# Heads 1 to 7's q and u made token-stationary in split halves, and the beginning reordered, in an eight-core decoder layer

## Chip, cores, metric

One Trainium2 chip, all 8 cores, each running the same program on its own tokens with all the weights. The metric is device microseconds of the slowest core.

## What is computed

One layer of a hybrid decoder on 512 prompt tokens and 8 sample tokens, in float32:

```python
q, k, v, u, vc = split(rmsnorm(h, g_mix) @ w_in)     # five groups of 8 heads x 128
q, k = per-head rmsnorm; u, vc = gelu; vc = layernorm(vc)
o_sb = stick_breaking(q, k, v)        # causal, sample tokens also over a paged cache
o_cm = u * (tril(W_s) vc + b)         # inside chunks of 128 positions
h = h + concat(rmsnorm(o_sb), rmsnorm(o_cm)) @ w_out
h = h + (silu(f @ w_gate) * (f @ w_up)) @ w_down,  f = rmsnorm(h)
h = h + sigmoid(rmsnorm(h) @ w_ple_gate) * (p @ w_ple_proj)
```

## The kernel before

Each core owns 64 prompt tokens and one sample token (MINE = 65), but makes the keys and values of all 513 columns itself. Activations lie feature-major: x is 16 K tiles of 128 features (KT) by 516 columns. The weights stream from HBM in units of 1 MB (128 x 2048) through a ring of slots (plan_ring, LOADS, UNITS); SyncE (SP) issues the loads strictly in the order of UNITS, each behind the release of its slot (release): early in the program there are three slots, so a unit takes the slot of the unit three places ahead of it.

Matrix products are made in one of two ways. **plain** (L1285) multiplies in float32: the weight block is stationary, the own tokens (x_mine, 112 or 129 columns) move, and every matmul is carried out as two passes. **three** (L1249) multiplies in fp32r: both sides are split into a rounded high half and the remainder, and high x high, high x low and low x high are added. The split of a unit is two jobs of 1024 columns: split_high (ScalarE, L648) writes the rounded copy, split_low (VectorE, L902) the remainder. Three job slots (JOB_SLOTS) hold them, so a split waits until the job three back is used (job_used). x itself is split the same way at the start, from eight pieces x_t, and GpSimd writes x_mine.

The stage around the change goes over the heads. Per head: k_job twice (L1266; K for all columns, 8 K tiles x 6 matmuls of 258 columns each), norm_sums and c_tile of the head before, q_tile and u_tile (L1292, L1300; 16 plain matmuls each), and scores of the head before. ScalarE squares k and q and makes rstd; VectorE takes u, makes the arguments of the norm, normalises k and q, takes c and z. In the first heads x_sums (L1256) needs ssq, which VectorE adds up from the eight squared pieces of x. Then come v, the chunk mixing and the paged cache, the output projection, and the feed-forward part, in which the own tokens are already stationary and split weights move in 512 columns (256 in the last product, ple).

Of the kernel before, what the change touches and what calls it, by code (L numbers as in the profile page):

```python
# [23 lines left out]
P = 128  # L24
# [4 lines left out]
HEADS = 8  # L29
# [35 lines left out]
SPLIT = [("k", i) for i in range(HEADS)] + [("v", i) for i in range(V_UNITS)]  # L65
UNITS = [SPLIT[0], ("q", 0), ("u", 0), SPLIT[1]]
for hd in range(1, HEADS):
    UNITS += [SPLIT[hd + 1], ("c", hd - 1), ("q", hd), ("u", hd)]
for j in range(V_UNITS):
    UNITS += SPLIT[HEADS + j + 1:HEADS + j + 2] + [("c", HEADS - 1)] * (j == 0)  # L70
    UNITS += [("oc", i) for i in OC_BETWEEN.get(j, ()) + OC_AFTER.get(j, ())]
# [11 lines left out]
JOBS = 2 * (HEADS + V_UNITS)  # L83
# [15 lines left out]
TAKE_P = {job + 6: a for job, a in P_AT.items()}  # L99

# [39 lines left out]
def release(kind, i):  # L140
# [5 lines left out]
    if kind in ("k", "gate", "up", "down"):  # L146
        return "w_lo_done", 2 * SPLIT.index((kind, i)) + 2
# [7 lines left out]
def plan_ring():  # L155
# [3 lines left out]
    for i, unit in enumerate(UNITS):  # L159
# [9 lines left out]
        if unit in LATE_FROM:  # L169
            j, slots = LATE_FROM[unit]  # L170
            free.extend((EARLY_SLOTS + n, ("job_used", 2 * (HEADS + j + 1))) for n in slots)
# [27 lines left out]
def build(nc, w_units, x_t, x_own, p_t, cache_k, cache_v, page_table, g_mix, g_out, g_ffn, g_ple, g_q, g_k, ln_g,  # L199
          ln_b, w_s_t, b_s, sb_bias, w_s00, b_s0, key_mask, mix_mask, y_t, k_t, v_rows, v_s_t, chunk_v_t):  # L200
    with ExitStack() as ctx:
# [126 lines left out]
        rows = sb("rows", [P, PAGES], I32)  # L328

# [58 lines left out]
        q_wide, u_wide = banks[:, 4, 0:WIDE], banks[:, 4, WIDE:2 * WIDE]  # L388
        q_ps, u_ps = q_wide[:, SPARE:WIDE], u_wide[:, SPARE:WIDE]
        q_sum_wide = banks[:, 7, HALF:HALF + WIDE]  # L390
# [93 lines left out]
        job_used = sem("job_used")  # L484
# [19 lines left out]
        def _(sp):  # L504
# [6 lines left out]
            load_x(sp, 0)  # L511
            sp.dma_start(unit_slot(0)[:, 0:JOB], w_units[0][:, 0:JOB]).then_inc(w_first_in, 16)
            load_x(sp, 2)
            sp.dma_start(unit_slot(0)[:, JOB:], w_units[0][:, JOB:]).then_inc(w_in[LOADS[0].slot], 16)
            load_x(sp, 4)
            load_x(sp, 6)
            for i in range(1, UNITS_AHEAD):
                load_unit(i)
# [3 lines left out]
            load_unit(UNITS_AHEAD)  # L522
# [7 lines left out]
            for i in range(UNITS_AHEAD + 1, len(UNITS)):  # L530
                load_unit(i)
# [105 lines left out]
        def _(act):  # L637
# [28 lines left out]
            for i in range(1, X_PIECES, 2):  # L666
                load_x(act, i)
            act.preload_act_table_set("natural_log_exp_and_others")
            act.wait_ge(gain_in, 16)
            for i in range(X_PIECES):  # L670
                act.wait_ge(x_in[i], 16)
# [3 lines left out]
                if i in (0, 3):  # L675
                    split_high(i // 3)
# [6 lines left out]
            for i in range(4):  # L683
# [3 lines left out]
            for i in range(4, X_PIECES):  # L687
# [8 lines left out]
            def square_k(hd):  # L696
                act.wait_ge(job_used, 2 * hd + 2)
# [29 lines left out]
            def take_v(a):  # L727
                for s in range(SLOT_CHUNKS):
                    if s < SLOT_CHUNKS - 1:
                        act.wait_ge(v_ready, (SLOT_CHUNKS - 1) * a + s + 1)  # L730
                    else:
                        act.wait_ge(job_used, JOBS // 2 + (JOBS // 4) * (a + 1))
# [46 lines left out]
            for hd in range(1, HEADS + 1):  # L779
                square_k(hd - 1)  # L780
                square_q(hd - 1)
                split_high(2 * hd + 2)
                rstd(hd - 1)
                split_high(2 * hd + 3)
# [11 lines left out]
            for j in range(1, V_UNITS):  # L796
                if j == V_UNITS // 2:
                    take_v(0)
                if j < V_UNITS - 1:
                    split_high(2 * (HEADS + j + 1))  # L800
                for step in between[j]:
                    step()
                if j < V_UNITS - 1:
                    split_high(2 * (HEADS + j + 1) + 1)
# [89 lines left out]
        def _(dve):  # L894
# [32 lines left out]

            dve.wait_ge(gain_in, 16)
            for i in range(X_PIECES):
                for k in (2 * i, 2 * i + 1):  # L930
# [4 lines left out]
                if i in (0, 3):  # L935
                    split_low(i // 3)
# [4 lines left out]
            for i in range(1, X_PIECES):  # L941
                if i == 4:
# [33 lines left out]
            def take_u(hd):  # L976
                dve.wait_ge(q_sq_done, hd + 1)
                dve.tensor_tensor(u[:, hd, :], u_ps, r_x[:, own], ALU.mult).then_inc(u_done, 1)
# [142 lines left out]
            for hd in range(1, HEADS + 1):  # L1121
                if 2 <= hd < HEADS:
                    take_z(hd - 2)
                take_u(hd - 1)
                if hd < HEADS:
                    split_low(2 * hd + 2)
                norm_args(hd - 1)
                if hd == HEADS:
                    take_z(hd - 2)
                normalise(hd - 1)  # L1130
                if hd == HEADS:
                    split_low(2 * hd + 2)
# [582 lines left out]
```

## Time and profile before

| | us |
|---|---|
| three runs | 862.84 median (860.78 to 863.42) |
| the profiled execution's own time | 862.74 |
| its span, slowest core (core 4) | 861.0 |
| spans of the eight cores | 848.1 to 861.0 |
| TensorE busy | 820.3 (95%) |
| VectorE, ScalarE busy | 542.9, 430.9 |
| HBM read | 229.97 MB, 268 GB/s over the span |

The span runs from the first to the last instruction of the slowest core; 1.7 us lie around it. PE is TensorE, PEld its weight loads, DVE VectorE, ACT ScalarE, POOL GpSimd. A busy time is the share in which an engine had something in work; which wait ends last is read stage by stage, from the chain of waits and the timeline.

### The profile page before, as it was taken

What the parts mean: (1) busy time and instruction counts of PE and PEld (TensorE: products, weight loads), DVE (VectorE), ACT (ScalarE), POOL (GpSimd) and SP (SyncE); (2) the same over time, 40 slices, a digit from 0 to 9 for tenths busy, and PEclk for the clock granted to TensorE, in tenths of its full rate; (3) what the DMA queues carried; (4) which work ended last, traced back from release to release, by engine and by line L of the source; (5) the groups of instructions that cost most, each with busy time, mean ns of one, the idle gap of its engine ahead of it and who ended that gap; (6) DMA issues with size and microseconds to landing.
All of it is one profiled execution on the core that took longest, in us unless ns stands there. A gap on an engine that the chain in (4) does not pass through costs nothing.

```text
span 861.0 us, 11873 instructions; the slowest of 8 cores (848.1 to 861.0 us)
## 1 busy us (share of the span) xinstructions
PE 820.3 (95%) x4922; PEld 640.0 (74%) x4922; DVE 542.9 (63%) x619; ACT 430.9 (50%) x497; POOL 46.6 (5%) x68
## 2 busy tenths in 40 slices
PE   3979999999999899999999999999999899999798
PEld 3979999999877788999755555565665455555698
DVE  4822211213569844514798999888878687777886
ACT  4621111111433410102787777777777576666784
POOL 4220000000011301100000000000000000000100
PEclk9998999999999999989999999999999899999999
DMA  8674445534343558978999999999999999999991
GB/s 265 211 242 142 188 196 197 197 142 158 142 149 125 178 206 310 319 290 295 290 338 345 344 335 335 344 359 297 340 345 349 321 346 344 350 329 341 343 373 51
DMA packets 36791, 231.82 MB, mean 269 GB/s; under 512 B 5824, under 2 KB 6592, under 8 KB 10496
## 3 DMA queue, kind: packets, MB, share of 16 engines
q1 hardware_dynamic: 33264, 220.00, 73.4%
q0 software_dynamic: 2752, 8.93, 3.2%
q10 hardware_dynamic: 720, 2.12, 0.8%
q8 instruction: 39, 0.64, 0.3%
q14 instruction: 16, 0.13, 0.1%
HBM read 229.97 MB, written 1.07 MB: 268 GB/s over the span
## 4 chain that ended last, share of the span: by engine, by line
PE 73%; DMA 18%; DVE 5%; ACT 2%; SPq 1%; issue 1%; POOL 0%; ACTq 0%; DVEq 0%
PE banks L1253 41%; PE banks L1289 10%; DMA late_ring<-w_units 9%; PE banks L1281 9%; PE banks L1404 7%; DMA ring<-w_units 5%; PE banks L1247 2%; DMA x_raw<-x_t 2%; DVE splits L907 2%; DMA pages<-cache_k,rows 1%; ACT splits L658 1%; DVE w_lo_late L907 1%; PE banks L1477 1%; PE banks L1538 1%; SPq L529 1%
## 5 line engine op out<-in xcount | busy, mean ns | idle before, releaser
L907 DVE TENSOR_TENSOR splits<-late_ring,splits 128x1024 fp32r<-128x1024 f32 x138 | 167.2, 1225 | 36.7 <-ACT splits L658 33.8
L658 ACT ACTIVATE splits<-late_ring 128x1024 fp32r<-128x1024 f32 x138 | 144.1, 1057 | 65.3 <-PE banks L1253 50.0
L1253 PE MATMUL banks<-splits,f_hi 128*65 128x512 f32 x472 | 147.8, 394 | 0.0
L658 ACT ACTIVATE splits<-ring 128x1024 fp32r<-128x1024 f32 x76 | 79.2, 1053 | 66.0 <-PE banks L1253 50.8
L907 DVE TENSOR_TENSOR splits<-ring,splits 128x1024 fp32r<-128x1024 f32 x76 | 92.4, 1227 | 28.2 <-ACT splits L658 27.6
L1281 PE MATMUL banks<-x_hi,splits 128*128 128x258 f32 x512 | 88.8, 292 | 14.1 <-DVE splits L907 11.2
L1289 PE MATMUL banks<-x_mine,ring 128*128 128x112 f32 (+1 forms) x768 | 91.4, 280 | 6.4 <-DMA ring<-w_units 5.8
L1253 PEld LDWEIGHTS banks<-splits,f_hi 128*65 128x65 f32 x472 | 63.3, 136 | 42.8
L1289 PEld LDWEIGHTS banks<-x_mine,ring 128*128 128x128 f32 x768 | 89.9, 197 | 6.9 <-DMA ring<-w_units 4.9
L1253 PE MATMUL banks<-splits,f_lo 128*65 128x512 f32 x236 | 92.8, 393 | 0.0
L1281 PEld LDWEIGHTS banks<-x_hi,splits 128*128 128x128 f32 x512 | 74.2, 197 | 14.2 <-issue 14.2
L1253 PE MATMUL banks<-splits,x_hi 128*128 128x512 f32 x256 | 82.0, 401 | 0.0
L1253 PE MATMUL banks<-splits,hidden_hi 128*65 128x512 f32 x232 | 74.4, 403 | 5.5 <-DVE hidden L1187 3.0
L907 DVE TENSOR_TENSOR w_lo_late<-late_ring,w_hi_late 128x1024 fp32r<-128x1024 f32 x56 | 67.7, 1223 | 16.4 <-ACT w_hi_late L658 15.3
L658 ACT ACTIVATE w_hi_late<-late_ring 128x1024 fp32r<-128x1024 f32 x56 | 58.2, 1056 | 19.8 <-PE banks L1253 11.3
L1253 PEld LDWEIGHTS banks<-splits,x_hi 128*128 128x128 f32 x256 | 47.2, 188 | 10.4 <-issue 0.5
L1253 PEld LDWEIGHTS banks<-splits,hidden_hi 128*65 128x65 f32 x232 | 31.5, 138 | 30.3 <-DVE splits L907 9.3
L1281 PE MATMUL banks<-x_lo,splits 128*128 128x258 f32 x256 | 52.9, 289 | 0.0
L983 DVE SCALAR_TENSOR_TENSOR z<-banks,bias,m_key 128x256 f32<-128x256 f32 x8 | 3.9, 484 | 76.1 <-PE banks L1320 76.0
L1253 PE MATMUL banks<-splits,x_lo 128*128 128x512 f32 x128 | 50.4, 394 | 0.0
L1253 PEld LDWEIGHTS banks<-splits,f_lo 128*65 128x65 f32 x236 | 32.0, 135 | 22.5
L1253 PE MATMUL banks<-splits,hidden_lo 128*65 128x512 f32 x116 | 46.5, 401 | 0.0
(241 smaller groups left out, 1208.2 us busy)
## 6 DMA issues: line engine op xcount, KB each, us to landing
late_ring<-w_units SPq DMA_DIRECT2D x106, 1024.0 KB, 18.9
ring<-w_units SPq DMA_DIRECT2D x86, 1024.0 KB, 11.8
middle_ring<-w_units SPq DMA_DIRECT2D x9, 1024.0 KB, 14.3
x_raw<-x_t SPq DMA_DIRECT2D x4, 516.0 KB, 14.2
brief_hi<-w_units SPq DMA_DIRECT2D x2, 1024.0 KB, 9.6
brief_lo<-w_units SPq DMA_DIRECT2D x2, 1024.0 KB, 11.1
x_raw<-x_t ACTq DMA_DIRECT2D x3, 516.0 KB, 12.7
ring<-w_units SPq DMA_DIRECT2D x2, 512.0 KB, 11.2
```

Of the source, the lines that this page charges most:

```text
L529: sp.dma_start(dst, src).then_inc(consts_in, 16)
L658: act.activation(w_high(job), src, ACT.Copy).then_inc(w_hi_done, 1)
L907: dve.tensor_tensor(w_low(job), src, w_high(job), ALU.subtract)\
L983: dve.scalar_tensor_tensor(out=z[:, :, hd, :], in0=z_ps.rearrange("p (c n) -> p c n", n=OWN), scalar=bias[:, hd:hd + 1], in1=m_key[:, :, : ...
L1247: return pe.matmul(dst, ones[:, :], src, start=first, stop=last)
L1253: mm = pe.matmul(acc, s, m, start=first and n == 0, stop=last and n == 2, **kw)
L1281: mm = pe.matmul(k_ps(hd)[:, a, :], w, x[:, k, a * HALF:(a + 1) * HALF], start=k == 0 and n == 0, stop=k == KT - 1 and n == 2)
L1289: mm = pe.matmul(acc, block_of(n, k), moving(k), start=k == 0, stop=k == KT - 1)
L1404: mm = pe.matmul(acc, block_of(n, t % 2 * HEADS + hd), wide(moving, hd), start=hd == 0, stop=hd == HEADS - 1)
L1477: mm = pe.matmul(av_ps[:, hd * OWN:(hd + 1) * OWN], v_tok[:, c, hd * P:(hd + 1) * P], z[:, c, hd, :], start=c == 0, stop=c == SLOT_CHUNKS - 1)
L1538: mm = pe.matmul(proj_ps(a)[:, t % 4, :], block_of(n, t % 8 * 2 + k), wide(p_wide, k), start=k == 0, stop=k == 1)
```

## The change

q and u of heads 1 to 7 join the split units: SPLIT now holds k, q and u of each head, six jobs per head. own_rows multiplies with x_hi or x_lo of the 65 own tokens stationary and 128 columns of split weights moving, and gives 65 rows by 128 columns in PSUM; ScalarE copies the rows of q and u (take_rows, qu_rows), and turn_rows turns both back with two transposes into the places q_ps and u_ps from which the rest goes on. c stays plain. Head 0's q and u stay plain too, but are made in pieces between the K tiles of head 0 (first_head), u in another PSUM bank. SP issues all of x, in the order of use, between the first weights; ScalarE issues none of it. UNITS is reordered so that a head's q, u, the c of the head before and the next k follow each other.

TensorE in the first head; banks<-x_hi,splits and banks<-x_lo,splits with 128x258 are K (L1281 before, L1335 now), banks<-x_mine,ring is q and u. Before, the end of K, q and u of head 0, and K of head 1:

```order
L1281 MATMUL banks<-x_hi,splits 128x258 x4
L1281 MATMUL banks<-x_lo,splits 128x258 x2
L1281 MATMUL banks<-x_hi,splits 128x258 x2
L1289 MATMUL banks<-x_mine,ring 128x112 x32
L1281 MATMUL banks<-x_hi,splits 128x258 x2
L1281 MATMUL banks<-x_lo,splits 128x258 x2
```

and now, from K tile 7 on:

```order
L1335 MATMUL banks<-x_hi,splits 128x258 x4
L1335 MATMUL banks<-x_lo,splits 128x258 x2
L1335 MATMUL banks<-x_hi,splits 128x258 x2
L1342 MATMUL banks<-x_mine,ring 128x112 x16
L1335 MATMUL banks<-x_hi,splits 128x258 x2
L1335 MATMUL banks<-x_lo,splits 128x258 x2
L1335 MATMUL banks<-x_hi,splits 128x258 x4
L1335 MATMUL banks<-x_lo,splits 128x258 x2
L1335 MATMUL banks<-x_hi,splits 128x258 x2
L1342 MATMUL banks<-x_mine,ring 128x112 x4
L1335 MATMUL banks<-x_hi,splits 128x258 x2
```

Half of q and of u now stand after K tile 7, the rest as four matmuls (two K tiles of q, two of u) after each two K tiles.

ScalarE in a steady head; splits<-ring is split_high, norm is rstd, k_sq and q_sq the squares. Before:

```order
L700 ACTIVATE k_sq<-banks 128x516
L704 ACTIVATE q_sq<-banks 128x65
L658 ACTIVATE splits<-ring 128x1024
L708 ACTIVATE norm<-norm 128x581
L709 ACTIVATE norm<-norm 128x581
L658 ACTIVATE splits<-ring 128x1024
```

and now:

```order
L790 ACTIVATE qu_rows<-banks 65x256
L667 ACTIVATE splits<-ring 128x1024
L712 ACTIVATE q_sq<-banks 128x65
L667 ACTIVATE splits<-ring 128x1024
L716 ACTIVATE norm<-norm 128x581
L717 ACTIVATE norm<-norm 128x581
L708 ACTIVATE k_sq<-banks 128x516
L667 ACTIVATE splits<-ring 128x1024 x4
```

Two splits a head became six, and the copy of the rows (qu_rows) stands behind four of them.

SP at the start; x_raw and x_last are the pieces of x, ring<-w_units a weight unit or half of one. Before (ScalarE issued the other four pieces of x):

```order
L369 DMA x_raw<-x_t 128x1032
L512 DMA ring<-w_units 128x1024
L369 DMA x_raw<-x_t 128x1032
L514 DMA ring<-w_units 128x1024
L369 DMA x_raw<-x_t 128x1032 x2
L509 DMA ring<-w_units 128x2048 x3
L521 DMA gain_q<-g_q 128x1
```

and now:

```order
L520 DMA ring<-w_units 128x1024
L375 DMA x_raw<-x_t 128x1032 x4
L518 DMA ring<-w_units 128x2048 x2
L525 DMA ring<-w_units 128x1024
L375 DMA x_raw<-x_t 128x1032 x3
L375 DMA x_last<-x_t 128x1032
L518 DMA ring<-w_units 128x2048
L531 DMA gain_q<-g_q 128x1
```

All of x is issued by SP, and units 1 and 2 (q and u of head 0) stand ahead of the second half of unit 0 and of x's second half.

```diff
-SPLIT = [("k", i) for i in range(HEADS)] + [("v", i) for i in range(V_UNITS)]
-UNITS = [SPLIT[0], ("q", 0), ("u", 0), SPLIT[1]]
-for hd in range(1, HEADS):
-    UNITS += [SPLIT[hd + 1], ("c", hd - 1), ("q", hd), ("u", hd)]
+SPLIT = [("k", 0)] + [(kind, i) for i in range(1, HEADS) for kind in "kqu"] + [("v", i) for i in range(V_UNITS)]
+UNITS = [("k", 0), ("q", 0), ("u", 0), ("k", 1), ("q", 1), ("c", 0), ("u", 1), ("k", 2)]
+for hd in range(2, HEADS):
+    UNITS += [("q", hd), ("u", hd), ("c", hd - 1), ("k", hd + 1) if hd < HEADS - 1 else ("v", 0)]
...
-    if kind in ("k", "gate", "up", "down"):
+    if kind in ("k", "gate", "up", "down") or (kind in ("q", "u") and i):
         return "w_lo_done", 2 * SPLIT.index((kind, i)) + 2
...
+            load_unit(1)
+            load_unit(2)
             sp.dma_start(unit_slot(0)[:, JOB:], w_units[0][:, JOB:]).then_inc(w_in[LOADS[0].slot], 16)
-            load_x(sp, 4)
-            load_x(sp, 6)
-            for i in range(1, UNITS_AHEAD):
-                load_unit(i)
+            for i in range(X_PIECES // 2, X_PIECES):
+                load_x(sp, i)
+            load_unit(3)
...
+            def take_rows(hd):
+                act.wait_ge(job_used, job_of("u", hd, 1) + 1)
+                act.activation(qu_rows[0:MINE, :], qu_tok_ps, ACT.Copy).then_inc(qu_taken, 1)
+            for hd in range(1, HEADS):
+                split_high(job_of("q", hd, 0))
+                if hd > 1:
+                    square_q(hd - 1)
+                split_high(job_of("q", hd, 1))
+                rstd(hd - 1)
+                square_k(hd)
+                for job in range(job_of("u", hd, 0), job_of("u", hd, 0) + 4):
+                    split_high(job)
+                take_rows(hd)
...
             for i in range(1, X_PIECES):
-                if i == 4:
+                if i == 1:
                     split_low(2)
                     split_low(3)
...
-                    if (hd, part, b) == (1, 1, 2):
+                    if (hd, part, b) == (1, 1, 3):
                         x_sums()
...
+            def own_rows(kind, hd):
+                cols = slice(0, P) if kind == "q" else slice(P, 2 * P)
+                if kind == "q":
+                    pe.wait_ge(q_done, hd)
+                    pe.wait_ge(u_done, hd)
+                for part in range(2):
+                    job = job_of(kind, hd, part)
+                    pe.wait_ge(w_lo_done, job + 1)
+                    for b in range(BLOCKS // 2):
+                        k = part * BLOCKS // 2 + b
+                        block = slice(b * P, (b + 1) * P)
+                        mm = three(qu_tok_ps[:, cols], (x_hi[:, k, own], x_lo[:, k, own],
+                                                        w_high(job)[:, block], w_low(job)[:, block]), k == 0, k == KT - 1)
+                    mm.then_inc(job_used, 1)
+            def turn_rows(hd):
+                pe.wait_ge(qu_taken, hd)
+                pe.transpose(q_ps, qu_rows[0:MINE, 0:P], ident[0:MINE, 0:MINE])
+                pe.transpose(u_ps, qu_rows[0:MINE, P:2 * P], ident[0:MINE, 0:MINE]).then_inc(u_ready, 1)
...
-            for hd in range(HEADS):
+            first_head()
+            for hd in range(1, HEADS):
                 k_job(hd, 0)
                 if hd == 1:
                     k_job(hd, 1)
-                if hd:
-                    norm_sums(hd - 1)
-                    c_tile(hd - 1)
-                if hd != 1:
-                    k_job(hd, 1)
-                q_tile(hd)
-                u_tile(hd)
-                if hd == HEADS - 1:
-                    norm_sums(hd)
-                if hd:
-                    scores(hd - 1)
+                norm_sums(hd - 1)
+                if hd == 1:
+                    c_tile(0)
+                else:
+                    k_job(hd, 1)
+                own_rows("q", hd)
+                if hd > 1:
+                    c_tile(hd - 1)
+                own_rows("u", hd)
+                scores(hd - 1)
+                turn_rows(hd)
+            norm_sums(HEADS - 1)
             c_tile(HEADS - 1)
```

VectorE's loop follows ScalarE's order (split_low for each split_high, take_c of the head before between the last two). Diff lines of first_head and of VectorE's loop are left out; the rows above show what they come to.

## Rows read from the trace of the kernel before

**Rows 1.** Core 4: window, us, busy PE PEld DVE ACT POOL, PEclk, DMA, GB/s
```profile
64.32:67.00 2.68, 2.68 (x12) 2.68 (x13) 0.00 (x0) 0.00 (x0) 0.00 (x0) 0.50 0.96 303
...
72.00:217.00 145.00, 144.64 (x1229) 143.82 (x1228) 32.31 (x59) 24.10 (x37) 3.25 (x6) 1.00 0.45 173
420.00:800.00 380.00, 374.05 (x1667) 221.31 (x1665) 318.29 (x281) 279.66 (x285) 0.00 (x0) 0.99 0.99 338
```

**Rows 2.** Timeline of the beginning: start, us, instruction, count [idle before <-releaser]
```profile
21.11 4.71 DVE L932 SCALAR_TENSOR_TENSOR x_lo<-x_raw,gain_mix,x_hi 128x516 fp32r<-128x516 f32 x6 [1.70 <-ACT x_hi L673]
...
22.06 0.48 PE L1281 MATMUL banks<-x_hi,splits 128*128 128x258 f32 x2 [2.85 <-DVE x_lo L932]
...
32.59 2.00 ACT L658 ACTIVATE splits<-ring 128x1024 fp32r<-128x1024 f32 x2 [3.37 <-DMA ring<-w_units]
...
36.03 3.76 DVE L946 TENSOR_TENSOR x_raw<-x_raw 128x1032 f32<-128x1032 f32 x3
...
36.49 0.48 PE L1281 MATMUL banks<-x_hi,splits 128*128 128x258 f32 x2
...
43.78 1.03 PE L1247 MATMUL banks<-ssq,ones 128*128 128x258 f32 x4
...
45.46 0.49 PE L1281 MATMUL banks<-x_hi,splits 128*128 128x258 f32 x2
...
64.32 6.66 PE L1289 MATMUL banks<-x_mine,ring 128*128 128x112 f32 x32 [4.76 <-DMA ring<-w_units]
```

**Rows 3.** DMA of 0 to 60 us, 40 slices of 1.5 us: bytes moved
```profile
GB/s 0 139 350 252 285 316 281 266 249 266 322 317 330 342 301 344 360 377 306 247 62 11 0 44 295 365 190 147 56 202 335 323 350 311 240 284 388 104 0 60
```

**Rows 4.** DMA issues of 60 to 240 us: count, KB each, median us to landing
```profile
ring<-w_units SPq DMA_DIRECT2D x27, 1024.0 KB, 5.9
```

**Rows 5.** Chain of waits, one head in the steady stage: start, us, what
```profile
71.83 5.83 PE banks L1281 x48
77.66 1.08 PE banks L1247 x6
78.74 3.59 PE banks L1289 x32
82.33 5.76 PE banks L1281 x48
88.09 7.13 PE banks L1289 x64
95.22 0.85 PE banks L1320 x8
```

**Rows 6.** Chain of waits, end of the heads
```profile
216.46 0.36 issue
216.82 1.33 PE banks L1247 x6
...
218.18 0.70 DVE norm L960
...
219.57 3.84 PE banks L1289 x32
```

**Rows 7.** Chain of waits later: matmuls on a stationary of 65 columns, and four transposes
```profile
400.01 0.18 PE banks L1501 x4
...
449.29 22.13 PE banks L1253 x96
471.42 0.25 PE banks L1526 x4
...
839.51 11.27 PE banks L1253 x96
```

**Rows 8.** Groups of 75 to 216 us, ScalarE, VectorE: count, busy us, mean ns, idle before
```profile
L658 ACT ACTIVATE splits<-ring 128x1024 fp32r<-128x1024 f32 x11 | 11.5, 1045 | 0.0
...
L700 ACT ACTIVATE k_sq<-banks 128x516 f32<-128x516 f32 x6 | 3.6, 601 | 36.7 <-PE banks L1281 36.7
...
L907 DVE TENSOR_TENSOR splits<-ring,splits 128x1024 fp32r<-128x1024 f32 x11 | 13.4, 1215 | 0.0
```

More of the change, by code:

```diff
@@ L82 @@
 SPLIT += [unit for unit in UNITS if unit[0] in ("gate", "up", "down", "ple")]
-JOBS = 2 * (HEADS + V_UNITS)
+JOBS = V_JOB + 2 * V_UNITS
 PLE_JOBS = 2 * KT
@@ L99, with job_of @@
 TAKE_P = {job + 6: a for job, a in P_AT.items()}
+def job_of(kind, i, part):
+    return 2 * SPLIT.index((kind, i)) + part
 def source_of(job):
@@ L170, in plan_ring @@
             j, slots = LATE_FROM[unit]
-            free.extend((EARLY_SLOTS + n, ("job_used", 2 * (HEADS + j + 1))) for n in slots)
+            free.extend((EARLY_SLOTS + n, ("job_used", V_JOB + 2 * (j + 1))) for n in slots)
         if unit == ("oc", OC_LAST - 1):
@@ L328, in build @@
         rows = sb("rows", [P, PAGES], I32)
+        qu_rows = sb("qu_rows", [P, 2 * P])
         banks = ctx.enter_context(nc.psum_tensor("banks", [P, 8, 512], F32))
@@ L529, in _ @@
                 sp.dma_start(dst, src).then_inc(consts_in, 16)
-            for i in range(UNITS_AHEAD + 1, len(UNITS)):
+            for i in range(UNITS_AHEAD, len(UNITS)):
                 load_unit(i)
@@ L681, in square_x @@
                 act.activation(x_piece(i), x_piece(i), ACT.Square).then_inc(x_sq_done, 1)
-            for i in range(4):
+            for i in range(2):
                 square_x(i)
@@ L686, in _ @@
             split_high(3)
-            for i in range(4, X_PIECES):
+            for i in range(2, X_PIECES):
                 square_x(i)
@@ L1266, in k_job @@
             def k_job(hd, part):
-                job = 2 * hd + part
+                job = job_of("k", hd, part)
                 pe.wait_ge(w_lo_done, job + 1)
@@ L1290, in plain, with first_head, k_piece, piece @@
                 return mm
-            def q_tile(hd):
-                if hd == 0:
-                    pe.wait_ge(x_mine_done, KT)
-                else:
+            def first_head():
+                def k_piece(i):
+                    pe.wait_ge(w_lo_done, i // 4 + 1)
+                    for k in (2 * i, 2 * i + 1):
+                        pe.wait_ge(x_lo_done, k + 1)
+                        cols = slice(k % 8 * P, (k % 8 + 1) * P)
+                        w_h, w_l = w_high(i // 4)[:, cols], w_low(i // 4)[:, cols]
+                        for n, (w, x) in enumerate(((w_h, x_hi), (w_h, x_lo), (w_l, x_hi))):
+                            for a in range(2):
+                                mm = pe.matmul(k_ps(0)[:, a, :], w, x[:, k, a * HALF:(a + 1) * HALF],
+                                               start=k == 0 and n == 0, stop=k == KT - 1 and n == 2)
+                    if i % 4 == 3:
+                        mm.then_inc(job_used, 1)
+                def piece(kind, i, acc):
+                    for k in (2 * i, 2 * i + 1):
+                        mm = pe.matmul(acc, block_of(AT[kind, 0], k), x_mine[:, k, wide_mine], start=k == 0,
+                                       stop=k == KT - 1)
+                    if i == X_PIECES - 1:
+                        mm.then_inc(q_ready if kind == "q" else u_ready, 1)
+                for i in range(4):
+                    k_piece(i)
+                for kind, acc in (("q", q_wide), ("u", u_first_wide)):
+                    after_load(kind, 0)
+                    for i in range(4):
+                        pe.wait_ge(x_mine_done, 2 * i + 2)
+                        piece(kind, i, acc)
+                for i in range(4, X_PIECES):
+                    k_piece(i)
+                    pe.wait_ge(x_mine_done, 2 * i + 2)
+                    piece("q", i, q_wide)
+                    piece("u", i, u_first_wide)
@@ L1418, in v_job @@
                 a, first_k = j // 4, 4 * (j % 4) + 2 * part
-                job = 2 * HEADS + 2 * j + part
+                job = V_JOB + 2 * j + part
                 pe.wait_ge(w_lo_done, job + 1)
@@ L1439, in _ @@
             pe.wait_ge(built, 1)
-            for hd in range(HEADS):
+            first_head()
+            for hd in range(1, HEADS):
                 k_job(hd, 0)
```

90 lines of the change are left out of this document (51 added, 39 removed).

## The prediction

> **What bounds the kernel now.** I read the views from coarse to fine. The table by stage [rows 1] comes first. From 72 to 217 us, where the heads' K, q, u and c are made, TensorE is busy 144.64 of 145 us at a granted clock of 1.00, while the DMA share is 0.45 and ScalarE and VectorE work 24.10 and 32.31 us. That stage is TensorE's alone, so a TensorE instruction saved there is time saved, and the other two engines have room. From 420 to 800 the DMA share is 0.99: there the weights stream at 338 GB/s.
>
> The timeline of the beginning [rows 2] shows three losses ahead of 72 us: TensorE pauses 2.85 us for x_lo at 22.06, reaches K of head 1 only at 36.49, and waits 4.76 us at 64.32 for u of head 1 (by the plan of the ring its slot comes from K of head 2). Behind that idle wait the granted clock is 0.50, 1.2 GHz of its two levels [rows 1], and the 32 passes of u take 6.66 us, where two tiles in the steady heads take 7.13 us [rows 5], 3.57 each: the wait costs another 3.1 us by the clock.
>
> The chain of waits [rows 5] gives one head, all TensorE: 5.83 (half of K) + 1.08 (norm sums) + 3.59 (c) + 5.76 (other half) + 7.13 (q and u) + 0.85 (scores) = 24.24 us. At 71.83 K of head 2 starts. At 219.57 c of head 7 starts, behind a gap of 3.11 us since 216.46 in which the norm sums, the scores of head 6 and VectorE's steps lie [rows 6].
>
> **The change, part 1: q and u of heads 1 to 7.** Removed per head: 64 plain passes, 7.13 us. Added: 16 weight tiles x 3 products x 2 = 96 matmuls of 128 moving columns on a stationary of 65. No row of the trace has fp32r with fewer than 256 moving columns, so the price is bounded by its neighbours [rows 7], all with a stationary of 65 columns. 96 matmuls with 512 columns took 22.13 us (0.2305 each), with 256 columns 11.27 (0.1174); four of one column, which show little but load and issue, 0.18 (0.045). The line through the first two falls by 0.0566 for 128 columns and gives 0.0608, above the floor of 0.045. I take 0.0608, as the line's nearest point is 256: 96 x 0.0608 = 5.84 us per head. Ends kept for the range and the rivals: 0.045 below (4.3 us), 0.1174 (11.27) and 0.2305 (22.13) above.
>
> The Trainium skill, "TensorE: Matmul & The Clock Gate", section "Back-to-back issue gap", speaks against the change: it gives about 81 ns for each 128-column pair of load and matmul in a sustained stream and 131 ns at 512. At 81 ns the head would pay 7.78 us and the sum below would end near 860; its 131 ns is not what this trace shows at 512 columns (230 ns), so I leave it as a rival.
>
> Turning back adds two transposes; four of that kind take 0.25 us [rows 7], so 0.13 per head. They wait for ScalarE's copy of 65x256, shorter than the 0.60 us of k_sq with 516 columns [rows 8]. The copy is queued behind the four splits of u and of the next K. The last of these may start when u's first half is used, and takes 1.05 us [rows 8]; u's second half is 24 matmuls, 1.46 us. So the copy starts when u ends and lies beside the scores (0.85). Cost zero; without that cover up to 0.6 + 1.05 per head.
>
> The splits of q and u are four more per head: 4 x 1.05 on ScalarE, 4 x 1.215 on VectorE [rows 8]. Both engines then work under 12 us of a 23 us head, and c (3.59) lies between q and u to cover u's splits, so I cost them at nothing. The three job slots let TensorE be two jobs ahead of the split; a job of q lasts 1.46 us and a split takes both engines 2.3, which two such jobs cover. The ring: K of the next head takes the slot of q, free with q's second split. VectorE does that behind the norm sums, which end 5.76 us before K does, and behind its norm step (0.70 [rows 6] and a short second one): 5.76 - 0.95 - 1.215 = 3.6 us before K ends. A unit lands in 5.9 us [rows 4], so 2.3 us after K's end, and its split can begin at 2.9 at the earliest. SP's queue only changes its order there.
>
> Per head: 5.84 + 0.13 - 7.13 = -1.16. For heads 2 to 7, 6 x 1.16 = **7.0 us gained**. At the end the scores of head 6, which lay inside the gap of [rows 6], now stand ahead of the turn: +0.85. Net **-6.1 us** between K of head 2 and c of head 7.
>
> **Part 2: the beginning.** I follow it by bytes. The rate row [rows 3], in slices of 1.5 us, adds up to 2.64 MB at 11.3 us, 5.26 at 20.1, 7.37 at 26.3, 8.42 at 29.8. In the new order (half of K0, four x pieces, q0, u0, K0's other half, four x pieces, K1) those are: half of K0 with x's first half; K0's second half; x complete; K1. So K tiles 0 to 7 are done by 15, half of q and u by 20.5 as they land. K0's second half is split by 20.1 + 1.05 + 1.22 = 22.4, and x's next piece rounded by 24 (0.79 per x_lo [rows 2], and about as much for x_hi ahead of it). Then TensorE has 8 K tiles at 0.73 (5.83 / 8) and half of q and u at 3.57: 9.4 us, to 33.4. The pause ahead of 24 brings the lower clock as at 64.32, whose price was 3.1; I take half of it: 35, against 36.49.
>
> Then the sums of x. Their VectorE chain is two splits of K1 and seven adds (3.76 / 3 = 1.25 each [rows 2]) plus 0.7. All adds now stand behind the splits, three of them stood ahead. K1 lands between 29.8 (the rate) and 32.6 (as now [rows 2], last in its queue both times); splits 3.3; adds 9.5: between 42.6 and 45.4, I take 44. TensorE would be there at 35 + 11 x 0.73 = 43. So here nothing is gained (43.78 now), and VectorE is what is late next.
>
> From there: sums 1.7 (43.78 to 45.46 [rows 2]), 5 K tiles 3.65, norm sums 1.08, c 3.59, q and u 5.84, scores 0.85, turn 0.13 = 16.8, so 60.8. K2's unit takes q1's slot, freed with that unit's second split: behind the norm sums (44 + 1.7 + 3.65 + 1.08 = 50.4), the norm step and the split, near 52.7. It lands 5.9 later, at 58.6; two splits (2.1) and the copy (0.6) end at 61.3. K of head 2 starts at 62: **-9.8 us**. What goes are the waits for c0 and for u of head 1, because the ring now loads q1, c0 and u1 in the slots of q0, u0 and K1, all free near 35, 15 us ahead of their use; the small constants that SP issues first have the time of head 0.
>
> **The sum.** 862.74 (the profiled execution's own time, 0.1 under the median 862.84) - 9.8 - 6.1 = **846.8, say 847**. After c of head 7 everything (v, pages, the late ring) is released by steps that move along, so I carry the gain whole, also into the stage where the weights stream [rows 1]. With the landing of K1 at its two ends and the waits at nothing or double, the beginning gives 7 to 12: 844.6 to 849.6. The price 0.045 instead of 0.0608 would take another 10.6: 834 at the lowest.
>
> **The rivals.**
> 1. *Slower:* the price of a short moving side does not fall with its columns. The one mechanism is fp32r at 128 columns on TensorE, the place own_rows, and it decides from 7 x 96 x d = 15.9, d = 0.024, a price of 0.0845. At 0.1174 the heads cost 6 x 4.27 + 0.85 = +26.5 and the beginning keeps -9.8 + 5.4: 885. At 0.2305: 961. For it: no row below 256 columns. Against: 256 to 512 is nearly proportional, intercept 0.004. Chance 0.15.
> 2. *No change:* load and matmul of a short pair overlap only half: 0.0608 + 0.045 / 2 = 0.083, 7.97 per head; the heads +6.7, the beginning -7.7: 862. Against: the long pairs show no sum of the two. The Trainium skill's 81 ns ("TensorE: Matmul & The Clock Gate", the same section) lies beside this price. Chance 0.05.
> 3. *Half the gain:* the copy or the next K's unit comes late by 1 us per head (a landing over 7 us in place of 5.9), 854; or the beginning gives nothing, since x's sums and K1's landing bind, 857. For it: the sums are already VectorE's. Chance 0.10.
> 4. The forecast: 0.70.
>
> **How the numbers follow.** A measurement of this kernel tells apart about 0.3%, 2.6 us. Faster takes the forecast, rival 3 and the better half of rival 2: 0.80. Same: 0.05. Slower: rival 1, 0.15. The forecast's own range is 838 to 853; the whole one goes on over rivals 3 and 2 to 866. Rival 1 and a little below 838 are left out.
>
> **What would show it.** Right: own_rows' 96 matmuls in some 5.8 us; a head's period near 23.1; K of head 2 at 62 with no wait for the ring; x's sums near 44 with TensorE waiting for ssq; transposes right behind the scores; DMA share 0.99 from 410 on. Wrong: own_rows over 8 us (rival 1 or 2), a wait of the transposes for qu_rows or of K for a split in each head (rival 3), or a stage after 217 us that lengthens by what the heads gave.

## The result, and the profile after

The changed kernel is faster by 1.3%: its time stands to that of the kernel before as 0.9868 (95% interval 0.983 to 0.9906). Run again later, beside three of the experiments, it gave 0.9871 (0.9847 to 0.9894). The profiled execution took 852.71 us, with a span of 850.9 us on core 1, the slowest. The forecast was 847. Comparisons leave disturbed runs out.

On the chain of waits of core 1 the gain lies in three places. K of head 2 starts at 69.83 instead of 71.83 us [rows 5] (2.0 us), from there to c of head 7 it is 141.97 instead of 147.74 us [rows 5, 6] (5.8 us), and from c of head 7 to the end 639.1 instead of 641.4 us (2.3 us). These figures set core 1 beside core 4, the slowest core before. The chain (start, us, what):

```profile
24.89 9.48 DMA ring<-w_units
34.39 1.07 ACT splits L667
35.55 1.85 DVE splits L930 x2
37.83 1.24 DVE x_raw L970
...
46.41 1.24 DVE x_raw L970
47.67 0.71 DVE ssq L971
48.42 2.09 PE banks L1282 x4
50.51 1.50 PE banks L1298 x8
52.01 6.34 PE banks L1314 x30
58.35 1.08 PE banks L1282 x6
59.43 3.59 PE banks L1322 x32
63.01 5.80 PE banks L1288 x96
68.81 0.89 PE banks L1398 x8
69.83 5.83 PE banks L1314 x48
75.65 1.08 PE banks L1282 x6
76.73 5.78 PE banks L1314 x48
82.52 2.92 PE banks L1288 x48
85.44 3.62 PE banks L1322 x32
89.06 2.90 PE banks L1288 x48
91.96 0.89 PE banks L1398 x8
92.97 5.83 PE banks L1314 x48
...
209.17 1.33 PE banks L1282 x6
...
211.80 3.84 PE banks L1322 x32
```

Read it in two parts. From 69.83 on every piece is TensorE's: q and u take 2.92 and 2.90 us, and a head takes 23.14 us (69.83 to 92.97), where it took 24.24 [rows 5]. Ahead of 48.42 the chain is not TensorE's: a landing, the splits of head 1's K, seven adds, the sum of squares. TensorE waits for that sum, as its timeline shows (in brackets the idle time before), and the windows show the clock behind the wait (columns as in [rows 1]):

```profile
48.42 2.09 PE L1282 MATMUL banks<-ssq,ones 128*128 128x258 f32 x4 [3.39 <-DVE ssq L971]
```

```profile
48.42:58.00 9.58, 9.58 (x41) 9.21 (x42) 2.21 (x4) 4.29 (x8) 0.00 (x0) 0.51 0.34 121
...
72.00:217.00 145.00, 143.33 (x1468) 142.00 (x1467) 66.21 (x92) 53.53 (x68) 3.79 (x7) 1.00 0.51 183
420.00:800.00 380.00, 371.27 (x1669) 221.07 (x1668) 318.66 (x285) 280.83 (x293) 2.54 (x4) 0.99 0.99 339
...
core 4: us, PE busy (x) PEld busy (x) DVE busy (x) ACT busy (x) POOL busy (x), PEclk, DMA share, GB/s
45.93:51.60 5.67, 5.67 (x45) 5.56 (x44) 2.09 (x4) 4.18 (x8) 0.00 (x0) 1.00 1.00 311
```

The sums and the 5 K tiles behind them took 9.93 us on core 1 (2.09 + 1.50 + 6.34 in the chain) at a granted clock of 0.51, the lower of its two levels. On core 4, where TensorE did not wait, the same three pieces took 5.51 us in its chain, at 1.00 (the last row above, whose window is a little wider):

```profile
46.07 1.00 PE banks L1282 x4
47.07 0.79 PE banks L1298 x8
47.86 3.72 PE banks L1314 x30
```

The slowest core is not the same one before and after, so here are all eight. The first scores start about 1 us ahead of K of head 2, the last ones lie in the v stage; the waits are TensorE's idle times in the timeline of each core.

| core | before: wait for u of head 1, us | before: first scores | changed: wait for ssq | changed: first scores | last scores, before | changed |
|---|---|---|---|---|---|---|
| 0 | 4.87 | 70.2 | 0 | 61.5 | 228.8 | 214.6 |
| 1 | 3.51 | 66.0 | 3.39 | 68.6 | 224.7 | 221.7 |
| 2 | 3.40 | 64.1 | 2.92 | 65.3 | 222.7 | 218.4 |
| 3 | 4.76 | 70.8 | 0 | 61.5 | 229.5 | 214.5 |
| 4 | 4.76 | 70.8 | 0 | 61.9 | 229.5 | 214.9 |
| 5 | 3.33 | 66.0 | 1.78 | 62.9 | 224.6 | 216.8 |
| 6 | 4.96 | 69.8 | 0 | 61.2 | 228.5 | 215.8 |
| 7 | 3.75 | 66.4 | 0 | 62.5 | 225.1 | 218.2 |
| mean | 4.17 | 68.0 | 1.01 | 63.2 | 226.7 | 216.9 |

Core 4, from whose rows the prediction was made, gained 8.9 us at the first scores. The mean core gained 4.8, and from the slowest to the slowest it is 2.2.

Two more waits have grown, both on every core. Ahead of K tile 8 of head 0 TensorE waits 2.4 to 5.1 us for x_lo (2.85 or less before), until 25.7 to 26.5 us, and behind it the granted clock falls to its lower level on all eight cores (0.50 on core 4 from 26 to 30 us). K of head 1 then starts between 36.7 and 38.6 us, on the mean core at 37.4, where it started at 36.3 before. And ahead of c of head 7, where the scores of head 6 no longer stand, TensorE waits 1.3 us for z; before it was 0.58. Behind that wait the clock stays at 1.00 on six cores and falls to 0.50 on cores 6 and 7, where c takes 5.46 instead of 3.84 us. Core 4; then c of head 7 before (core 4) and now (cores 0 and 6):

```profile
25.75 0.77 PE L1335 MATMUL banks<-x_hi,splits 128*128 128x258 f32 x2 [3.04 <-DVE x_lo L958]
...
37.86 0.48 PE L1314 MATMUL banks<-x_hi,splits 128*128 128x258 f32 x2
```

```profile
219.57 3.84 PE L1289 MATMUL banks<-x_mine,ring 128*128 128x129 f32 x32 [0.58 <-DVE z L983]
...
204.69 3.84 PE L1322 MATMUL banks<-x_mine,ring 128*128 128x129 f32 x32 [1.31 <-DVE z L1007]
...
204.34 5.46 PE L1322 MATMUL banks<-x_mine,ring 128*128 128x129 f32 x32 [1.31 <-DVE z L1007]
```

### The profile page after: what moved, and what is told of

It is laid out like the page before. It is cut to its first block, busy times and chain, and to the rows that moved or that the text cites. A ratio compares the mean times of both kernels' runs of the same rounds, so it can differ in the third digit from the quotient of the medians.

```text
span 850.9 us, 12448 instructions; the slowest of 8 cores (841.9 to 850.9 us)
## 1 busy us (share of the span) xinstructions
PE 813.4 (96%) x5160; PEld 632.8 (74%) x5160; DVE 576.9 (68%) x647; ACT 463.3 (54%) x532; POOL 48.7 (6%) x68
## 4 chain that ended last, share of the span: by engine, by line
PE 69%; DMA 20%; DVE 7%; ACT 2%; issue 1%; SPq 1%; POOL 0%; ACTq 0%; DVEq 0%
PE banks L1288 43%; DMA late_ring<-w_units 13%; PE banks L1314 9%; PE banks L1484 7%; DMA ring<-w_units 6%; PE banks L1322 3%; PE banks L1282 3%; DVE splits L930 2%; ACT splits L667 1%; DMA pages<-cache_k,rows 1%; DVE x_raw L970 1%; DVE w_lo_late L930 1%; PE banks L1559 1%; PE banks L1620 1%; PE banks L1398 1%
## 5 line engine op out<-in xcount | busy, mean ns | idle before, releaser
L930 DVE TENSOR_TENSOR splits<-ring,splits 128x1024 fp32r<-128x1024 f32 x104 | 125.6, 1222 | 87.0 <-ACT splits L667 85.8
L667 ACT ACTIVATE splits<-ring 128x1024 fp32r<-128x1024 f32 x104 | 108.5, 1056 | 132.2 <-PE banks L1288 77.5
L1288 PE MATMUL banks<-splits,x_hi 128*65 128x128 f32 (+1 forms) x704 | 124.6, 289 | 0.0
L1288 PEld LDWEIGHTS banks<-splits,x_hi 128*65 128x65 f32 (+1 forms) x704 | 88.8, 155 | 10.4 <-issue 0.5
L1288 PE MATMUL banks<-splits,x_lo 128*65 128x128 f32 (+1 forms) x352 | 91.8, 286 | 0.0
L1314 PE MATMUL banks<-x_hi,splits 128*128 128x258 f32 x448 | 77.5, 291 | 0.0
L1314 PEld LDWEIGHTS banks<-x_hi,splits 128*128 128x128 f32 x448 | 64.6, 195 | 0.1
L1288 PEld LDWEIGHTS banks<-splits,x_lo 128*65 128x65 f32 (+1 forms) x352 | 54.6, 155 | 5.6
L930 DVE TENSOR_TENSOR w_lo_late<-ring,w_hi_late 128x1024 fp32r<-128x1024 f32 x36 | 43.3, 1221 | 6.3 <-ACT w_hi_late L667 5.9
L1288 PE MATMUL banks<-w_hi_late,f_hi 128*65 128x512 f32 x116 | 45.7, 394 | 0.0
```

The costliest lines, as they stand in the source:

```text
L667: act.activation(w_high(job), src, ACT.Copy).then_inc(w_hi_done, 1)
L930: dve.tensor_tensor(w_low(job), src, w_high(job), ALU.subtract)\
L1288: mm = pe.matmul(acc, s, m, start=first and n == 0, stop=last and n == 2, **kw)
L1314: mm = pe.matmul(k_ps(hd)[:, a, :], w, x[:, k, a * HALF:(a + 1) * HALF], start=k == 0 and n == 0, stop=k == KT - 1 and n == 2)
```

## The experiments

**My theory ahead of them** was this: the heads give their 5.8 us, the new beginning gives up to 9 on cores that don't wait for the sum of squares, and the adds, all moved behind the splits of head 1's K, take it away on others. The rival: one of the two parts gives nothing. As the time is that of the slowest core and changes place from run to run, I also use the mean of the eight spans over the timed runs of a kernel, set against the same mean of the kernel before in the same set of runs.

| kernel | ratio (95%) | mean span to before, us | first / last scores, mean core |
|---|---|---|---|
| heads only | 0.9857 (0.9842 to 0.9873) | -11.8 | 60.5 / 216.4 |
| beginning only | 1.002 (1.0002 to 1.0037) | +2.1 | 70.6 / 229.4 |
| change, old adds | 0.9847 (0.9831 to 0.9863) | -11.5 | 60.8 / 214.6 |
| change, adds in gaps | 0.9849 (0.9834 to 0.9864) | -11.5 | 61.0 / 215.9 |
| ring only | 1.064 (1.0613 to 1.0666) | +55.6 | 75.9 / 285.3 |
| constants later | 0.9863 (0.9841 to 0.9886) | -10.5 | 62.1 / 217.4 |
| turn first | 0.9934 (0.991 to 0.9958) | -5.7 | 64.5 / 221.8 |
| wait filled | 0.989 (0.9867 to 0.9914) | -9.2 | 63.6 / 218.2 |
| change again | 0.9871 (0.9847 to 0.9894) | -10.9 | 62.2 / 216.2 |
| old adds again | 0.987 (0.9848 to 0.9892) | -12.0 | 61.6 / 216.1 |
| heads only, q's split ahead | 0.9835 (0.9812 to 0.9857) | -14.1 | 60.7 / 215.0 |
| old adds, q's split ahead | 0.9838 (0.9815 to 0.9862) | -12.7 | 61.2 / 215.5 |

The first four ran as one set (chip 14 in the record), the next four and the last four as two more (chip 5 both times); each set has its own runs of the kernel before. A difference between sets is weaker evidence than one inside a set.

**1. The two parts apart.** Heads only: the changed kernel with SP's first loads, the beginning of ScalarE and VectorE, and TensorE's head 0 as before, but the ring's new order.

```diff
-                for i in range(4):
-                    k_piece(i)
...
+                plain("q", 0, q_wide, lambda k: x_mine[:, k, wide_mine]).then_inc(q_ready, 1)
+                plain("u", 0, u_wide, lambda k: x_mine[:, k, wide_mine]).then_inc(u_ready, 1)
...
-                if (hd, part, b) == (1, 1, 3):
+                if (hd, part, b) == (1, 1, 2):
```

> Theory (the heads' turn is worth its 5.8 us whatever the beginning does): K of head 2 starts near 72 us as before the change, the six periods behind it last about 23.1 us each, so the time is about 863 - 6 = 857 us, ratio to the kernel before 0.993. Rival A (the heads' part is worth less than it looks, because what TensorE saves there comes back as a wait for the ring): 860 us or more, ratio 0.997 or more. Rival B (the slow cores of the changed kernel lost time in the beginning, so that the heads alone give more than the whole change): 851 us or less, ratio 0.986 or less.

Beginning only: the kernel before with first_head, the new load order and the new order of squares and adds.

```diff
-            for hd in range(HEADS):
+            first_head()
+            for hd in range(1, HEADS):
                 k_job(hd, 0)
...
-                if i == 4:
+                if i == 1:
                     split_low(2)
```

> Theory (on most cores the new beginning brings K of head 2 forward by 4 to 9 us, on the slowest it is used up by TensorE's wait for the sum of squares and the half clock behind it): K of head 2 at 61 to 64 us on the cores without that wait and at 68 to 70 us on those with 2 us or more of it; periods of 24.25 us as before; time about 861 us, ratio 0.997. Rival A (the beginning gives what was forecast on every core): 853 us, ratio 0.989. Rival B (the beginning gives nothing or costs): 863 us or more, ratio 1.000 or more.

My theory fell in both. In the first run it is Rival B that came nearest: the heads alone give the whole gain of the change. In the second Rival B held: the beginning alone costs 2 us, and its first scores come at 68 us or later on every core. In it TensorE waits for the sum of squares and then for u of head 1 as before, here on core 4:

```profile
45.99 1.14 PE L1249 MATMUL banks<-ssq,ones 128*128 128x258 f32 x4 [3.35 <-DVE ssq L949]
67.86 5.39 PE L1289 MATMUL banks<-x_mine,ring 128*128 128x112 f32 x32 [4.92 <-DMA ring<-w_units]
```

With the heads' new ring order and the old beginning, no core waits for u, and the first scores come 7.5 us earlier on the mean core (68.0 to 60.5). Rows of before price this: the wait, 4.17 us on the mean core; u behind it, 5.65 us on the mean core, most of it at the lower clock, against 3.57, 2.1; head 1's own q and u, 7.13 to 5.80, 1.3; together 7.6. Behind the first scores stands a new wait, which these 7.6 do not hold. On core 3 it was the longest:

```profile
61.84 2.00 ACT L667 ACTIVATE splits<-ring 128x1024 fp32r<-128x1024 f32 x2 [5.53 <-DMA ring<-w_units]
...
64.16 0.37 PE L1362 MATMUL banks<-ident,qu_rows 65*128 65x65 f32 x1 [3.77 <-ACT qu_rows L791]
```

ScalarE's copy of head 1's rows is queued behind the splits of head 2's K, and these wait for its unit. On the mean core TensorE waits 1.6 us there, in the changed kernel 0.2 (0.55 and 0.80 on cores 5 and 7).

**2. The adds.** Old adds: three of the seven ahead of the splits again. In the gaps: three in VectorE's wait for the second half of head 0's K, two more ahead of the splits of head 1's K; ScalarE's squares alike.

```diff
-                if i == 1:
+                if i == 4:
                     split_low(2)
```

> This is the changed kernel with the squares 0 to 3 and the adds 1 to 3 ahead of the splits of head 1's K again, as in the kernel before. Theory (moving all seven adds behind those splits made the sum of squares late): three of the adds fall into VectorE's 4 us of idle time, the sum of squares comes near 43.5 us instead of 47.7 us on the slowest core, TensorE waits under 0.5 us for it on every core, the granted clock behind it stays at 1.00, K of head 2 starts at 65 us or earlier on every core, and the time is 846 to 849 us, ratio 0.981 to 0.984 (the changed kernel 0.987). Rival (the slowest core is set by the landing of head 1's K unit): K of head 1 starts later by what the adds take, TensorE waits for its splits instead of for the sum, and the time stays at 851 to 855 us.

```diff
                 if i == X_PIECES // 2:
+                    for n in range(1, 4):
+                        add_squares(n)
                     split_low(1)
...
-                if i == 1:
+                if i == 6:
                     split_low(2)
```

> This is the changed kernel with squares 0 to 3 and adds 1 to 3 ahead of the split of the second half of head 0's K unit (both engines wait there some 5 us for its DMA), squares 4 and 5 and adds 4 and 5 ahead of the splits of head 1's K, the rest behind. Theory: the sum of squares comes near 41 us, no core waits for it, the clock stays at 1.00 behind it, K of head 2 starts at 65 us or earlier on every core, and the time is 845 to 848 us, ratio 0.980 to 0.983. Rival A (the DMA landings set the slowest core): 851 to 855 us as with the change. Rival B (the squares and adds in that gap hold the splits of head 0's K back on a core whose unit lands early): TensorE waits for these splits by up to 4 us, and the time is 855 us or more.

The wait for the sum is gone on all cores in both, and the first scores come at 60 to 62 us on every core. The time followed only in part: both ratios lie just above the theory's ranges, and both times within the rival's. So I ran changed and mended kernel side by side.

> This is the changed kernel once more, so that it stands on the same chip as the three that follow. Theory (its own order of squares and adds costs it 2 to 3 us on the mean core and more on the slowest, by TensorE's wait for the sum of squares and the half clock behind it): the last scores start 2 to 3 us later than with the old adds, on one to three cores TensorE waits 1.5 us or more for the sum, the spans of the eight cores have a mean 1 to 3 us above that of the kernel with the old adds, ratio 0.985 to 0.989. Rival (the waits were an accident of one profiled execution): the mean span is within 0.7 us of that of the kernel with the old adds.

> This is the changed kernel with the old order of squares and adds once more, beside the changed kernel on the same chip. Theory: no core waits 0.5 us for the sum of squares, the last scores start 2 to 3 us earlier than in the changed kernel, the mean span is 1 to 3 us below it, ratio 0.982 to 0.986. Rival: the mean span is within 0.7 us of the changed kernel's.

Again the changed kernel waits for the sum, 0.4 to 2.6 us on six cores, and the mended one does not. Its mean span is 1.1 us shorter (848.3 to 847.2, with run-to-run deviations of 1.0 and 0.4 over five and four runs). That is the low end of what I expected, and with these deviations it is not told from nothing: the 95% interval reaches from about zero to 2.3 us. The ratio of 0.987 missed its range, the last scores start no earlier (216.2 and 216.1), and the time of the slowest core can't tell the two apart. So the old order removes the wait, as the traces show, but a gain in time is not shown; the best estimate is 1 us on the mean core, not the 3.4 of waiting and 4.4 of lower clock (9.93 against 5.51) that core 1 of the first profile showed. What hides it in part is the wait ahead of c of head 7: behind it the clock fell on four cores of the mended kernel and on two of the changed one.

**3. Is it the wait or the clock?** 16 matmuls more on x_hi ahead of the wait:

```diff
+                for n in range(16):
+                    pe.matmul(pair_ps[:, n % 2, :], x_hi[:, n, 0:P], x_hi[:, n, 0:HALF], start=True, stop=True)
                 pe.wait_ge(ssq_added, 1)
```

> This is the changed kernel with 16 matmuls of 258 columns more, some 3.7 us of TensorE's time, ahead of the wait for the sum of squares; their sums are overwritten, so the output stays. Theory (on the slow cores half of the loss is the wait itself, the other half the half clock that follows it): the granted clock stays at 1.00 behind the wait on every core, K of head 2 starts at 62 to 66 us on every core, so the slowest get earlier by 2 to 5 us and the others later by 1 to 3.7 us, and the ratio stays at 0.985 to 0.989. Rival (the clock falls for another reason): the clock behind the wait stays at 0.5 on one or two cores, and K of head 2 starts at 70 us or later there, ratio 0.989 or more.

The granted clock is 1.00 in the windows from 49 to 67 us on all eight cores, and the first scores come between 62.7 and 65.6 us: as the theory has it. The 16 matmuls took 2.06 us, not the 3.7 that I put down; every core pays them, also one that would not have waited, and the time is no better.

**4. What holds head 2's K?** First, the constants' loads behind the unit of head 2's u, on the kernel with old adds:

```diff
+            for i in range(UNITS_AHEAD, AT["u", 2] + 1):
+                load_unit(i)
             for dst, src in ((gain_out[:, :], g_out), (gain_ffn[:, :], g_ffn), (gain_ple[:, :], g_ple),
...
-            for i in range(UNITS_AHEAD, len(UNITS)):
+            for i in range(AT["u", 2] + 1, len(UNITS)):
```

> This is the changed kernel with the old order of the squares and adds, and with the twelve loads of constants that only later stages read put behind the unit of head 2's u on SyncE's queue (GpSimd's gathers of the first two key pages follow them, as they wait for these constants). Theory (K of head 2 now waits for its unit's landing, which constants and pages hold up in a stretch in which the DMA engines are busy to 0.9 and more): ScalarE's wait of 0.7 to 3 us for that unit goes, K of head 2 starts at 56 to 59 us on every core, the last scores start 153 us later, the mean core ends 2 to 4 us earlier than with the old adds alone, ratio 0.978 to 0.982. Rival A (K's unit waits for its place in the ring, not for bytes): K of head 2 stays at 60 to 62 us, ratio 0.984 to 0.986. Rival B (the constants then hold up the units of heads 2 and 3): TensorE waits for a split of q or u there, ratio 0.985 or more.

Rival A held. Of Rival B the ratio came, but not its wait: no split of q or u is waited for, and what is late on cores 3 and 5 is the unit of c of head 1 (1.63 and 0.57 us). ScalarE still waits for the unit of head 2's K (3.56 us on core 1), though the DMA engines now stand still from 33 to 37.5 us and again from 51 to 55.5 (second fence: bytes moved on the same core from 0 to 60 us, in slices of 1.5 us):

```profile
62.42 2.00 ACT L669 ACTIVATE splits<-ring 128x1024 fp32r<-128x1024 f32 x2 [3.56 <-DMA ring<-w_units]
```

```profile
GB/s 0 115 389 150 185 229 319 297 358 347 350 279 363 362 338 278 311 256 298 361 129 10 0 0 0 11 120 328 257 262 208 235 377 306 5 0 5 208 289 306
```

So the unit waits for its place, not for bytes. The place is freed by VectorE's second split of head 1's q, which the program puts behind the norm's arguments. Moved ahead of them for head 1, on the heads-only kernel and on the one with old adds:

```diff
+                if hd == 1:
+                    split_low(job_of("q", hd, 1))
                 norm_args(hd - 1)
-                split_low(job_of("q", hd, 1))
+                if hd > 1:
+                    split_low(job_of("q", hd, 1))
```

> This is the kernel with the old beginning and the new heads (the first experiment), and VectorE's second split of head 1's q ahead of the arguments of the norms of head 0, not behind them. Theory (K of head 2 waits for its place in the ring, which that split frees): the load of K of head 2 is issued 1.5 to 2 us earlier, TensorE's wait of 0.9 to 3.8 us for the rows of head 1 falls to 0 to 2 us, the last scores start 1 to 2.5 us earlier than without it (216.4 us on the mean core), ratio 0.983 to 0.985. Rival (the DMA engines' bytes set the landing): the wait stays, ratio 0.985 to 0.987.

> This is the changed kernel with the old order of squares and adds, and with that second split of head 1's q ahead of the norms' arguments. Theory: what is left of TensorE's wait for head 1's rows there (0.3 to 0.9 us on four cores) goes, as K of head 2 lands 1.5 us earlier; the last scores start 0.3 to 1 us earlier than with the old adds alone (214.6 us on the mean core), ratio 0.981 to 0.985, the lowest of all. Rival (TensorE is the bound there by then): no difference from the old adds alone.

TensorE's wait for head 1's rows falls from 1.6 to 0.3 us on the mean core in the first (six cores have none, one still 2.5), and from 0.2 to none in the second; the last scores start 1.4 and 0.6 us earlier. The first of these pairs compares two sets. These two kernels have the lowest ratios. The heads-only one needs no new beginning at all, and its mean span is 3.1 us below that of the changed kernel in the same set (845.2 to 848.3). The intervals of the ratios still overlap. The two kernels of this pair differ in the beginning alone, and the old one stands 1.3 us ahead (845.2 to 846.5): inside one set, too, the new beginning gains nothing.

**5. The ring's order alone**, in the kernel before:

```diff
-    UNITS += [SPLIT[hd + 1], ("c", hd - 1), ("q", hd), ("u", hd)]
+    UNITS += [("c", hd - 1), ("q", hd), ("u", hd), SPLIT[hd + 1]]
```

> This is the kernel before with one edit: the ring's order, c of the head before, q, u and then K of the next head, instead of that K first (q and u stay plain fp32 tiles, the beginning is the old one). Theory (what brought K of head 2 forward is that the unit of head 1's u no longer stands behind K of head 2 in the ring, not the new order of the beginning): TensorE's wait of 3.4 to 5 us for that unit goes to under 1 us, K of head 2 starts at 62 to 65 us on the mean core (68.0 before), the periods of the heads stay at 24.25 us, and the time is 859 to 861 us, ratio 0.993 to 0.996. Rival A (the bytes set it, whatever their order): the wait only moves to K of head 2, which still starts at 67 to 69 us, ratio 0.998 to 1.002. Rival B (in the heads behind, K's unit now comes late each time): periods above 24.5 us, ratio above 1.002.

Rival B, and far beyond it. The old program of ScalarE splits the next K ahead of the norms of the head before. Its unit now takes the place of c and lands late, and TensorE's q waits for the norms queued behind that split. Core 0:

```profile
62.00 1.06 ACT L658 ACTIVATE splits<-ring 128x1024 fp32r<-128x1024 f32 x1 [14.31 <-DMA ring<-w_units]
...
67.54 10.03 PE L1289 MATMUL banks<-x_mine,ring 128*128 128x112 f32 x64 [12.41 <-DVE q L973]
```

Every head pays it (207 to 211 us from the first to the last scores, 158.7 before). The run doesn't isolate the wait for u. It shows that the ring's order is only to be had with the order of the splits, which the heads' part brings along.

**6. The cover of the copy:** the transposes ahead of the scores.

```diff
-                scores(hd - 1)
                 turn_rows(hd)
+                scores(hd - 1)
```

> This is the changed kernel with the two transposes ahead of the scores in each head, so that ScalarE's copy of the rows has no cover on TensorE. Theory (the copy of 0.38 us and its two semaphores lie behind the scores): each of seven heads gets longer by 0.4 to 0.9 us, TensorE waits for the copy in each, the stretch from K of head 2 to the last scores gets 3 to 6 us longer, ratio 0.990 to 0.994. Rival (TensorE's queue or the scores' own wait hides it anyway): the heads' period stays at 23.14 us, ratio 0.985 to 0.988.

As the theory has it: TensorE waits in each head, and on cores 0 to 2, where the clock stays at 1.00, the stretch from the first to the last scores, six heads long, takes 156.4 us instead of the 153.0 of the changed kernel, 0.57 per head.

```profile
87.39 0.28 PE L1378 MATMUL banks<-ident,qu_rows 65*128 65x65 f32 x1 [0.47 <-ACT qu_rows L790]
...
111.23 0.28 PE L1378 MATMUL banks<-ident,qu_rows 65*128 65x65 f32 x1 [0.47 <-ACT qu_rows L790]
```

## Why the prediction held, and where it failed

- **The time** came out at 852.71, not 846.8: 10.0 us of the 15.9 forecast. Only 7.8 of the 10.0 (2.0 + 5.8) belong to terms of the sum. The 2.3 behind c of head 7 are luck, as the slowest core is another one. From its own last scores to its end core 1 took 629.3 us before and 629.2 now, and core 4 took 631.5 before. Without these 2.3 us the time would lie at 855, outside the forecast's own 838 to 853.
- **What bounds the heads** was right: TensorE's busy time in 72 to 217 us went from 144.64 to 143.33, and the engine's work per head sets the period.
- **The price of own_rows** was right: 5.80 us for 96 (0.0604 each) against 0.0608 from the line through 512 and 256 columns. Rivals 1 and 2 fell with it. The 81 ns that the Trainium skill ("TensorE: Matmul & The Clock Gate", section "Back-to-back issue gap") gives for a pair at 128 columns don't hold here: this trace shows 60.4.
- **The copy at nothing** was right from head 2 on, where the transposes follow the scores with no idle time; experiment 6 prices the lost cover at 0.57 us per head, below the bound of 1.65. In head 1 it failed on some cores: there the copy stands behind a split that waits for a landing, the wait that rival 3 named.
- **The splits at nothing** was right: a head takes 23.14 us against 23.08 forecast, though VectorE and ScalarE work twice as long in that stage (66.21 and 53.53 us against 32.31 and 24.10 [rows 1]).
- **-6.1 from head 2 to c of head 7** came out as -5.8. The 0.85 lost at the end was right in kind: the wait for z grew from 0.58 to 1.3 us. The clock that falls behind it on two cores was not foreseen.
- **-9.8 in the beginning is the step that failed**, as a size: 2.0 on the slowest cores' chains. On core 4, where the rows came from, the waits that the ring's order was to remove did go, and it gained 8.9 at the first scores. The sum took this core's gain for the program's. Before, core 4 was among the four that waited 4.76 us and more for u; the other four waited 3.3 to 3.8 us and had their first scores some 4 to 6 us earlier, so they had less to gain.
- **The sums of x** were put at 44 us, from a landing of head 1's K between 29.8 and 32.6 seen on one core. On core 1 it came at 34.4 (ScalarE's split in the chain above), the sum at 48.4, and the clock behind the wait was not costed. That is the second case of rival 3 on two or three cores. On the other five TensorE does not wait for the sum at all, as it comes there itself only at 45.2 to 46.6 us, not at 43. Experiment 3 shows that the clock follows the wait; what this order costs in time experiment 2 does not settle.
- **Where the gain of the beginning comes from:** the prediction named the ring's order for the waits that go, and that held; but it also let K of head 1 start 1.5 us earlier by the pieces of head 0, at 35. That step failed on every core: on core 4 it starts at 37.9, 1.4 us later than before, as the next piece of x is ready at 25.75 in place of 24, and the rest of head 0, put at 9.4 us and 1.6 for the clock, takes 12.1. Experiment 1 shows no gain from the new beginning, and by itself a loss of 2 us.
- **Carried whole to the end** nearly held: from the last scores to the end the mean core takes 628.3 us before and 629.6 after, so 8.5 of its 9.8 us arrive.
- **The chances:** the forecast, rival 3 and half of rival 2 make 0.825 for faster, not 0.80.

## What to carry to other kernels

When the time is that of the slowest of several cores, read the stretch that a term rests on from every core: a wait on the profiled core may be the worst of all, and its cure brings another core to the front. When units share a few places in a ring, the order of the loads, of the splits that free the places, and of everything queued behind those splits is one decision; look for the step that frees the place before looking at bytes. A copy that is free behind other work stays free only while nothing ahead of it on its engine waits.

## What the runs showed of the hardware

The price of an fp32r matmul went on falling with its columns below the last row that the trace had: 230, 117 and 60.4 ns at 512, 256 and 128 moving columns, on 65 stationary ones. And idle stretches of TensorE can cost twice, but their length alone does not say when. Behind 3.39 and 2.92 us of waiting for the sum of squares the granted clock was 0.51 and 0.79 over the next 8 to 10 us (cores 1 and 2), behind 1.78 us on core 5 it stayed at 1.00. Behind the 1.31 us ahead of c of head 7 it stayed at 1.00 on core 0 and fell to 0.50 on core 6; why on the one and not on the other stays open.
